# Two waits in place of one where four tiles share a k: the rounded input first, its remainder after

## The chip, the cores and the metric

The kernel runs on one core of a Trainium2 chip. The metric is the device time of one execution in microseconds (us); beside it stands a profile of one execution, with the start and duration of every instruction of each engine. The engines are TensorE (PE in the profile, its weight loads PEld), VectorE (DVE), ScalarE (ACT), GpSimd (POOL) and SyncE (SP, which issues the DMAs). They run side by side and wait for one another by semaphores.

## The reference

512 tokens of width 1024 go through two layers of a first block and one layer of a second block. All in float32:

```
first block, per layer:
  h = rms_norm(x, g_pre_mix) * (1 + sc_mix) + sh_mix          # gains and shifts from c @ w_ada
  u = h @ w_in -> x_m, z, glu_a, glu_b
  gated branch:  conv31(glu_a * sigmoid(glu_b)), group norm, silu
  mLSTM branch:  conv4(x_m), q, k, v, gates, chunked recurrence, head norm, sigmoid(z)
  x = x + gt_mix * rms_norm(concat(branches) @ w_out, g_post_mix)
  h = rms_norm(x, g_pre_mlp) * (1 + sc_mlp) + sh_mlp
  x = x + gt_mlp * rms_norm(square(relu(h @ w_ff1)) @ w_ff2, g_post_mlp)
second block, one layer:
  proj = rmsnorm(x) @ w_in_2 -> two attention branches (top-k by an index; sliding window), gates
  x = x + mix @ w_out_2
  x = x + square(relu(rmsnorm(x) @ w_up_2)) @ w_down_2
  result = rmsnorm(x)
```

The width of each MLP's hidden layer is 4096; every product above has 1024 or more rows of weights to sum over.

## The kernel before

A float32 product is made of three faster matmuls. Each operand is split in two: a part rounded to the matmul's format ("high") and what is left ("low", the remainder). A product is then high x high, low weights x high input, high weights x low input, all summed in one PSUM bank; the helper `product` (L2462 to L2466) issues these three. For weights, ScalarE makes the high part and GpSimd the low part, in a ring of four chunks of 512 rows by 256 columns that SyncE's queue loads in order: a chunk is loaded into its place in the ring when the semaphore `done` says that the matmuls on the chunk four before it have ended. For the input `h` of a stage, 8 tiles of 128 features by 512 tokens (index k), ScalarE writes the high tile and raises `hh_ready`, and VectorE then writes the low tile and raises `hs_ready`.

Output tiles of 128 by 512 stand in four PSUM banks in turn (`bank(o)` is `PB[o % 4]`). A bank may be written again when its tile has been taken out (`taken`; `wait_bank` waits for it). Most outputs are made in pairs of tiles: a chunk of four k for one tile, then for the other, then the second chunk (`use_pair`). The first four tiles behind a norm are made by `use_quad` instead: k is the outer loop, and the four tiles are worked in turn within it, so that the first matmuls can run while the later k of the input are still being made. A quad is 8 k x 4 tiles x 3 = 96 matmuls. There are 15: the first gated projection of each of the two layers, the first four hidden tiles of each of the four MLP groups in each layer, the first projection of the second block, and the first four hidden tiles of its four MLP groups. Before each k the quad waits once:

```
for k in range(NT):
    need(k)                       # hs_ready: the remainder of input tile k
    for m in range(4):
        ...
        if k == 0:
            wait_bank(pe, place, o + m)
        ins = product(...)        # three matmuls
        if kk == KC - 1:          # k = 3 and k = 7: done, for the ring and for the tile's reader
            ins.then_inc(done.sem, 1)
```

An MLP group (`mlp_group`, `token_group`) is one quad, two pairs, and then the second product of the MLP on these eight hidden tiles. Its hidden tiles are read as soon as they are done: ScalarE writes relu of the bank (L1134), VectorE multiplies the bank by that, which is the square, and so frees the bank (L1811); ScalarE rounds the square (L1149) and VectorE makes its remainder (L1803). The pair behind the quad starts with the bank of the quad's first tile. In the second block's MLP the second product has tokens in rows, and its four banks are added to the rows by VectorE (L2426); the next group's quad uses these banks. In the gated projections the first two tiles of a quad are taken out by ScalarE's sigmoid (L1222). In the second block the quad's tiles are turned by a rotary embedding: ScalarE swaps four times 32 rows out of the bank (L1414), VectorE multiplies the bank (L2230), which frees it; the index product follows the quad in the first of these banks.

Between a stage and the next one's norm (`boundary`) TensorE has only short sums and spreads to do; `keep_busy` adds matmuls there whose result nobody reads (L2549). VectorE's turn for tile t is: scaled value (L1752), the products for the next tile's residual (L1744, L1747), then the remainder of tile t (L1758, L1761 where nothing is added). ScalarE rounds the value as soon as it is there (L1119, L1121). In layer 0's first norm the instructions are L1686, L1119 and L1692.

Of the kernel before, what the change touches and what calls it, by code (L numbers as in the profile page):

```python
# [32 lines left out]
P = 128  # L33
T = 512
D = 1024
NT = D // P
# [22 lines left out]
KC = 4  # L59
# [5 lines left out]
I_GLU, I_XM, I_V, I_Q, I_K, I_GATE, I_Z, I_OUT, I_FF = 0, 16, 24, 26, 28, 30, 32, 40, 56  # L65
# [4 lines left out]
O_GLU, O_XM, O_V, O_Q, O_K, O_VT, O_Z, O_HEAD, O_OUTH, O_FF = 0, 16, 24, 32, 40, 48, 56, 64, 80, 88  # L70
# [83 lines left out]
class Plan:  # L154
# [9 lines left out]
    def split(self, i):  # L164

        return i + 1 - sum(g <= i for g in self.plain)
# [75 lines left out]
LAYER = layer_plan()  # L242
# [13 lines left out]
J_FF = J_OUT + 8  # L256

U_IQ, U_IK, U_AQ, U_AK, U_AV, U_BQ, U_BK, U_BV, U_MIX = 0, 4, 5, 9, 10, 11, 15, 16, 17
U_BR, U_OUT, U_FF = 41, 57, 65
# [51 lines left out]
SECOND = second_plan()  # L311
# [4 lines left out]
def program(nc, w, out):  # L316

    ctx = ExitStack()
    with ctx:
# [15 lines left out]
        SA, SB_, SC, SD = 0, SLOT, 2 * SLOT, 3 * SLOT  # L335
# [15 lines left out]
        def tile_r(slot, t):  # L351
            return region_r[:, slot + t * T:slot + (t + 1) * T]
# [3 lines left out]
        ring_low = sb("ring_low", [P, RING, KC, CW], F32R)  # L356
        ring_high = sb("ring_high", [P, RING, KC, CW], F32R)
# [159 lines left out]
        hh_ready = Signal(sem("h_high_ready"), 16)  # L517
        hs_ready = Signal(sem("h_split_ready"), 16)
# [96 lines left out]
        def chunk_slot(i):  # L615
            return i % RING
# [50 lines left out]
        def wait(eng, place, signal, n):  # L667
            eng.wait_ge(signal.sem, place.value(signal, n))
# [26 lines left out]
        def bank(o):  # L695
            return PB[o % 4]
# [1764 lines left out]
        def _(pe):  # L2461
            def product(out_ap, high, low, rhs_high, rhs_low, start, stop):  # L2462

                pe.matmul(out_ap, high, rhs_high, start=start, stop=False)  # L2464
                pe.matmul(out_ap, low, rhs_high, start=False, stop=False)  # L2465
                return pe.matmul(out_ap, high, rhs_low, start=False, stop=stop)  # L2466
# [25 lines left out]
                for kh in range(2):  # L2492
                    use_half(place, plan, i, o, slots, kh, need, amid if kh else None)

            def use_quad(place, plan, i, o, slots, need):

                for k in range(NT):
                    need(k)
                    for m in range(4):
                        c = i + 2 * (k // KC) + m // 2  # L2500
                        s, kk, at = chunk_slot(c), k % KC, m % 2 * P
                        if kk == 0 and m % 2 == 0:
                            wait(pe, place, low_ready, plan.split(c))
                        if k == 0:
                            wait_bank(pe, place, o + m)
                        ins = product(bank(o + m)[:], ring_high[:, s, kk, at:at + P], ring_low[:, s, kk, at:at + P],
                                      tile_r(slots[0], k), tile_r(slots[1], k), k == 0, k == NT - 1)
                        if kk == KC - 1:
                            ins.then_inc(done.sem, 1)

# [107 lines left out]

            def mlp_group(place, plan, i0, o0, k0, between=None, amid=None):
                h = Need(lambda k: wait(pe, place, hs_ready, 8 + k + 1))  # L2620
                use_quad(place, plan, i0, o0, (SA, SB_), h)
                for p in range(2, 4):
                    use_pair(place, plan, i0 + 2 * p, o0 + 2 * p, (SA, SB_), h)
                f = Need(lambda k: wait(pe, place, fs_ready, k0 + k + 1))
                for p in range(4):
                    use_pair(place, plan, i0 + 8 + 2 * p, o0 + NT + 2 * p, (SC, SD), f, amid if p == 3 else None)
                    if between is not None:
                        between(p)
# [13 lines left out]
            for l in range(LAYERS):  # L2642
# [13 lines left out]
                def normed(k):  # L2656
                    if l == 0 and k == 2:
                        first_sums(2)
                        first_sums(3)
                    if l == 0 and k == 3:  # L2660
                        first_columns_out(2)
                        first_columns_out(3)
                    wait(pe, place, hs_ready, k + 1)

                h = Need(normed)
                for p in range(4):
                    if p == 0:
                        use_quad(place, LAYER, I_GLU, O_GLU, (SA, SB_), h)
                    else:
                        use_pair(place, LAYER, I_GLU + 4 * p, o_glub(2 * p), (SA, SB_), h)  # L2670
                        use_pair(place, LAYER, I_GLU + 4 * p + 2, o_glua(2 * p), (SA, SB_), h)
                    if l == 0:
                        ada_columns(place, ADA_FIRST + p)
# [287 lines left out]
            for p, (col, n) in enumerate(PROJ[:P_GATE]):  # L2961
                o = FIRST_OF[p]
                if p == 0:
                    use_quad(place, SECOND, 0, o, (SA, SB_), need)
                elif p == 1:
                    pass
                elif n == CW and p < P_SCORES:
                    use_pair(place, SECOND, CHUNK_OF[p], o, (SA, SB_), need)
                elif n == CW:
                    for kh in range(2):  # L2970
                        turn = 4 * (p - P_SCORES) + 2 * kh
                        use_half(place, SECOND, CHUNK_OF[p], o, (SA, SB_), kh, need, lambda: score_pair(turn))
                        score_pair(turn + 1)
                else:
                    s = CHUNK_OF[p] % RING
                    high, low = (whole(ring[:, s, :, :], NT * n) for ring in (ring_high, ring_low))
                    wait(pe, place, low_ready, SECOND.split(CHUNK_OF[p]))
                    wait_bank(pe, place, o)
                    for k in range(NT):
                        need(k)  # L2980
                        ins = product(bank(o)[0:n, :], high[:, k * n:(k + 1) * n], low[:, k * n:(k + 1) * n],
                                      tile_r(SA, k), tile_r(SB_, k), k == 0, k == NT - 1)
                    ins.then_inc(done.sem, 1)
                if p == 3:
                    wait_taken(pe, place, U_IK)
                    for s in range(BLK):
                        ins = pe.transpose(PM[0][:, s * IH:(s + 1) * IH], ik_raw[HD:IK, s * P:(s + 1) * P],
                                           ident[HD:IK, HD:IK])
                    ins.then_inc(ik_sums.sem, 1)
                    pe.matmul(PM[1][0:HD, :], ones[0:HD, 0:HD], ik_raw[0:HD, :], start=True, stop=True).then_inc(ik_sums.sem, 1)  # L2990
                if p == 4:
                    pe.wait_ge(ik_squared.sem, 1)
                    pe.matmul(PM[2][0:HD, :], ones[0:HD, 0:HD], ik_tmp, start=True, stop=True).then_inc(ik_sums.sem, 1)
# [116 lines left out]

            def token_group(place, last=False):
                h = Need(lambda k: wait(pe, place, hs_ready, 8 + k + 1))
                use_quad(place, SECOND, J_FF, U_FF, (SA, SB_), h)
                for p in range(2, 4):
                    use_pair(place, SECOND, J_FF + 2 * p, U_FF + 2 * p, (SA, SB_), h)
                f = Need(lambda k: wait(pe, place, fs_ready, k + 1))
                for half in range(2):
                    for c in range(NT // 2):
                        i = J_FF + 8 + 4 * half + c
                        high, low = (whole(ring[:, chunk_slot(i), :, :], 2 * T) for ring in (ring_high, ring_low))  # L3120
                        wait(pe, place, low_ready, SECOND.split(i))
                        for s in range(BLK):
                            o = U_FF + NT + BLK * half + s
                            if c == 0:
                                wait_bank(pe, place, o)
                            for kk in range(2):
                                k = 2 * c + kk
                                f(k)
                                ins = product(bank(o)[:], tile_r(SC, k)[:, s * P:(s + 1) * P], tile_r(SD, k)[:, s * P:(s + 1) * P],
                                              high[:, kk * T:(kk + 1) * T], low[:, kk * T:(kk + 1) * T],  # L3130
                                              k == 0, k == NT - 1)
                            if last and half and c == NT // 2 - 1:
                                ins.then_inc(rows_done.sem, 1)
                            elif s % 2:
                                ins.then_inc(done.sem, 1)
# [28 lines left out]
```

## Time and profile before

| what | us |
|---|---|
| median of the runs | 2307.96 (2306.85 to 2312.73, 3 runs) |
| the profiled execution | 2303.62 |
| its span, first to last instruction | 2301.8 |
| TensorE busy | 2243.8, 97% of the span |
| VectorE, ScalarE, GpSimd busy | 1264.1, 987.9, 1129.9 |

In a timeline a row has the start in us from the span's beginning, the duration in us, the engine, the line, the operation with output and input, how many instructions are merged in the row, and in brackets the idle time of the engine before it with what ended that. Matmuls overlap: a matmul of 0.39 us is followed by the next after 0.23, so the distance of starts counts, and the end of a merged row of matmuls is a modelled one.

### The profile page before, as it was taken

What the parts mean: (1) busy time and instruction counts of PE and PEld (TensorE: products, weight loads), DVE (VectorE), ACT (ScalarE), POOL (GpSimd) and SP (SyncE); (2) the same over time, 40 slices, a digit from 0 to 9 for tenths busy, and PEclk for the clock granted to TensorE, in tenths of its full rate; (3) what the DMA queues carried; (4) which work ended last, traced back from release to release, by engine and by line L of the source; (5) the groups of instructions that cost most, each with busy time, mean ns of one, the idle gap of its engine ahead of it and who ended that gap; (6) DMA issues with size and microseconds to landing.
All of it is one profiled execution on the core that took longest, in us unless ns stands there. A gap on an engine that the chain in (4) does not pass through costs nothing.

```text
span 2301.8 us, 28928 instructions
## 1 busy us (share of the span) xinstructions
PE 2243.8 (97%) x10534; PEld 1770.3 (77%) x10534; DVE 1264.1 (55%) x2053; ACT 987.9 (43%) x1598; POOL 1129.9 (49%) x596
## 2 busy tenths in 40 slices
PE   7999999999999999999999999999999999999998
PEld 4886667788888888766688888887767678888886
DVE  4999846862542789995266122147676653221222
ACT  3368453232232334775234233143666653332332
POOL 2698733644434648885364444363422233444442
PEclk9999999899999999999999999999999999999999
DMA  8532204444455423221122332332221122332332
GB/s 314 174 92 74 66 24 146 164 151 151 164 165 173 165 73 92 92 76 46 46 83 78 96 100 91 100 95 76 83 64 56 56 83 94 99 100 87 104 94 90
DMA packets 206661, 240.38 MB, mean 104 GB/s; under 512 B 9762, under 2 KB 172378, under 8 KB 206554
## 3 DMA queue, kind: packets, MB, share of 16 engines
q1 hardware_dynamic: 206554, 238.97, 32.5%
q8 instruction: 65, 1.06, 0.2%
q14 instruction: 42, 0.34, 0.0%
HBM read 236.84 MB, written 2.10 MB: 104 GB/s over the span
## 4 chain that ended last, share of the span: by engine, by line
PE 51%; DVE 3%; POOL 2%; issue 1%; ACT 1%; DMA 0%; DVEq 0%; POOLq 0%; SPq 0%; ACTq 0%
PE product L2464 16%; PE product L2466 15%; PE product L2465 15%; DVE side L1852 1%; PE side L3005 1%; POOL ring_low L936 1%; PE product L3040 1%; POOL slot_f L967 1%; PE side L3025 1%; POOL slot_f L989 1%; PE product L2813 1%; PE side L2797 0%; PE side L2952 0%; DVE slot_f L1852 0%; PE side L2556 0%
## 5 line engine op out<-in xcount | busy, mean ns | idle before, releaser
L936 POOL TENSOR_TENSOR ring_low<-ring_f,ring_high 128x1024 fp32r<-128x1024 f32 (+1 forms) x349 | 846.9, 2431 | 1051.7 <-ACT ring_high L1062 1050.7
L2464 PE MATMUL product<-slot_r,ring_high 128*128 128x512 f32 (+1 forms) x2536 | 1009.8, 398 | 11.6 <-ACT slot_f L1260 4.1
L2466 PE MATMUL product<-slot_r,ring_high 128*128 128x512 f32 (+1 forms) x2536 | 991.1, 391 | 0.0
L2465 PE MATMUL product<-slot_r,ring_low 128*128 128x512 f32 (+1 forms) x2536 | 990.4, 391 | 0.0
L1062 ACT ACTIVATE ring_high<-ring_f 128x1024 fp32r<-128x1024 f32 (+1 forms) x349 | 367.7, 1056 | 706.7 <-DMA ring_f<-in_w_ff 335.6
L2464 PEld LDWEIGHTS product<-slot_r,ring_high 128*128 128x128 f32 (+1 forms) x2536 | 477.3, 188 | 143.0 <-issue 33.7
L2466 PEld LDWEIGHTS product<-slot_r,ring_high 128*128 128x128 f32 (+1 forms) x2536 | 477.2, 188 | 101.9
L2465 PEld LDWEIGHTS product<-slot_r,ring_low 128*128 128x128 f32 (+1 forms) x2536 | 477.8, 188 | 97.6 <-issue 1.9
L1811 DVE SCALAR_TENSOR_TENSOR va<-product,sqt 128x512 f32<-128x512 f32 x96 | 66.3, 692 | 351.6 <-ACT sqt L1134 350.3
L1852 DVE SCALAR_TENSOR_TENSOR side<-slot_f,cols,side 128x512 f32<-128x512 f32 x326 | 217.2, 746 | 0.0
L1829 DVE TENSOR_TENSOR slot_f<-product,slot_f 128x512 f32<-128x512 f32 x64 | 44.1, 690 | 181.4 <-PE product L2466 181.4
L1134 ACT ACTIVATE sqt<-product 128x512 f32<-128x512 f32 x96 | 57.1, 595 | 111.2 <-PE product L2466 110.3
L2464 PE MATMUL product<-ring_high,slot_r 128*128 128x512 f32 x256 | 99.6, 389 | 0.0
L2465 PE MATMUL product<-ring_high,slot_r 128*128 128x512 f32 x256 | 99.6, 389 | 0.0
L2466 PE MATMUL product<-ring_low,slot_r 128*128 128x512 f32 x256 | 99.6, 389 | 0.0
L2426 DVE SCALAR_TENSOR_TENSOR slot_f<-product,inv_cols,slot_f 128x512 f32<-128x512 f32 x32 | 22.7, 747 | 138.0 <-PE product L2466 138.0
L1649 DVE SCALAR_TENSOR_TENSOR side<-slot_f,cact,side 128x512 f32<-128x512 f32 x120 | 90.7, 756 | 6.2 <-DMA slot_f<-in_w_ada 1.2
L1803 DVE TENSOR_TENSOR slot_r<-va,slot_r 128x512 fp32r<-128x512 f32 x96 | 93.1, 979 | 0.3
L967 POOL TENSOR_TENSOR slot_f<-slot_f,sqt 128x512 f32<-128x512 f32 x60 | 80.4, 1361 | 10.6 <-ACT sqt L1174 10.6
L967 POOL TENSOR_TENSOR slot_f<-slot_f,va 128x512 f32<-128x512 f32 x60 | 82.4, 1395 | 1.3 <-ACT va L1174 1.3
L1098 ACT ACTIVATE slot_f<-slot_f 128x512 f32<-128x512 f32 x32 | 20.2, 630 | 109.5 <-DVE slot_f L2171 56.0
L1149 ACT ACTIVATE slot_r<-va 128x512 fp32r<-128x512 f32 x96 | 60.0, 625 | 3.8 <-DVE va L1811 2.9
(312 smaller groups left out, 2168.3 us busy)
## 6 DMA issues: line engine op xcount, KB each, us to landing
ring_f<-in_w_ff SPq DMA_DIRECT2D x128, 512.0 KB, 3.9
slot_f<-in_w_ada SPq DMA_DIRECT2D x48, 1024.0 KB, 7.1
ring_f<-in_w_in SPq DMA_DIRECT2D x96, 512.0 KB, 3.9
ring_f<-in_w_out SPq DMA_DIRECT2D x40, 512.0 KB, 3.4
ring_f<-in_w_up SPq DMA_DIRECT2D x32, 512.0 KB, 3.7
ring_f<-in_w_down SPq DMA_DIRECT2D x32, 512.0 KB, 3.6
slot_f<-in_x SPq DMA_DIRECT2D x4, 512.0 KB, 5.2
ring_f<-in_w_v SPq DMA_DIRECT2D x4, 512.0 KB, 3.7
```

What stands on the lines that cost most here:

```text
L936: pool.tensor_tensor(whole(ring_low[:, s, :, :], n), whole(ring_f[:, s, :, :], n), whole(ring_high[:, s, :, :], n).bitcast(F32), ALU.subtr ...
L967: pool.tensor_tensor(tile(SC, t), tile(SC, t), tap[u % 4], ALU.add).then_inc(tap_used.sem, 1)
L1062: act.activation(whole(ring_high[:, s, :, :], n), whole(ring_f[:, s, :, :], n), ACT.Copy).then_inc(high_ready.sem, 1)
L1134: act.activation(sqt[:, t % 2, :], bank(o0 + t)[:], ACT.Relu).then_inc(relu_ready.sem, 1)
L1149: act.activation(tile_r(SC, t), va[:, t % 2, :], ACT.Copy).then_inc(fh_ready.sem, 1)
L1649: ins = dve.scalar_tensor_tensor(ada_acc[:] if b and kk == 3 else PM[0][:], ada_raw(slot, b)[:, kk, :], c_col, PM[0][:], ALU.mult, ALU.add)
L1803: dve.tensor_tensor(tile_r(SD, t), va[:, t % 2, :], tile_r(SC, t).bitcast(F32), ALU.subtract).then_inc(fs_ready.sem, 1)
L1811: dve.scalar_tensor_tensor(va[:, t % 2, :], bank(o0 + t)[:], 0.0, sqt[:, t % 2, :], ALU.max, ALU.mult).then_inc(taken[(o0 + t) % 4].sem, 1)
L1852: ins = dve.scalar_tensor_tensor(sum_out, src(t, k, T), wk, sum_in, ALU.mult, ALU.add)
L2464: pe.matmul(out_ap, high, rhs_high, start=start, stop=False)
L2465: pe.matmul(out_ap, low, rhs_high, start=False, stop=False)
L2466: return pe.matmul(out_ap, high, rhs_low, start=False, stop=stop)
```

## The change

In `use_quad` the twelve matmuls of one k are put in another order. First come the eight that need only the rounded input, two for each of the four tiles; then a second wait; then the four on the remainder, one for each tile. The wait ahead of the eight is for the rounded tile (`hh_ready`), the second one for the remainder (`hs_ready`). The signal `done` is now given by the last four. The callers pass both waits; in the first projection of layer 0 the side matmuls that stood in the wait for k = 2 and k = 3 stay ahead of the first wait of the same k. Pairs, banks, the ring, the busy-keeping matmuls and all other engines' instructions are as before.

```diff
-            def use_quad(place, plan, i, o, slots, need):
+            def use_quad(place, plan, i, o, slots, high, split):
 
                 for k in range(NT):
-                    need(k)
+                    high(k)
                     for m in range(4):
                         c = i + 2 * (k // KC) + m // 2
                         s, kk, at = chunk_slot(c), k % KC, m % 2 * P
...
                             wait(pe, place, low_ready, plan.split(c))
                         if k == 0:
                             wait_bank(pe, place, o + m)
-                        ins = product(bank(o + m)[:], ring_high[:, s, kk, at:at + P], ring_low[:, s, kk, at:at + P],
-                                      tile_r(slots[0], k), tile_r(slots[1], k), k == 0, k == NT - 1)
+                        for part in (ring_high, ring_low):
+                            pe.matmul(bank(o + m)[:], part[:, s, kk, at:at + P], tile_r(slots[0], k),
+                                      start=k == 0 and part is ring_high, stop=False)
+                    split(k)
+                    for m in range(4):
+                        c = i + 2 * (k // KC) + m // 2
+                        s, kk, at = chunk_slot(c), k % KC, m % 2 * P
+                        ins = pe.matmul(bank(o + m)[:], ring_high[:, s, kk, at:at + P], tile_r(slots[1], k),
+                                        start=False, stop=k == NT - 1)
                         if kk == KC - 1:
                             ins.then_inc(done.sem, 1)
...
             def mlp_group(place, plan, i0, o0, k0, between=None, amid=None):
                 h = Need(lambda k: wait(pe, place, hs_ready, 8 + k + 1))
-                use_quad(place, plan, i0, o0, (SA, SB_), h)
+                use_quad(place, plan, i0, o0, (SA, SB_), lambda k: wait(pe, place, hh_ready, 8 + k + 1), h)
...
-                    wait(pe, place, hs_ready, k + 1)
-
-                h = Need(normed)
+                    wait(pe, place, hh_ready, k + 1)
+
+                h = Need(lambda k: wait(pe, place, hs_ready, k + 1))
                 for p in range(4):
                     if p == 0:
-                        use_quad(place, LAYER, I_GLU, O_GLU, (SA, SB_), h)
+                        use_quad(place, LAYER, I_GLU, O_GLU, (SA, SB_), normed, h)
...
-                    use_quad(place, SECOND, 0, o, (SA, SB_), need)
+                    use_quad(place, SECOND, 0, o, (SA, SB_), lambda k: wait(pe, place, hh_ready, k + 1), need)
...
-                use_quad(place, SECOND, J_FF, U_FF, (SA, SB_), h)
+                use_quad(place, SECOND, J_FF, U_FF, (SA, SB_), lambda k: wait(pe, place, hh_ready, 8 + k + 1), h)
```

## Rows read from the trace of the kernel before

**Rows 1.** The page: span, and TensorE's busy time, share and instructions.
```profile
span 2301.8 us, 28928 instructions
PE 2243.8 (97%) x10534; PEld 1770.3 (77%) x10534; DVE 1264.1 (55%) x2053; ACT 987.9 (43%) x1598; POOL 1129.9 (49%) x596
```

**Rows 2.** Stretches: us, each engine's busy us, granted clock, DMA share, GB/s.
```profile
1216.00:1222.00 6.00, 6.00 (x18) 3.53 (x18) 5.78 (x9) 1.38 (x2) 4.51 (x2) 0.83 0.00 0
1600.00:1610.00 10.00, 8.63 (x39) 6.01 (x38) 8.40 (x10) 8.22 (x15) 3.96 (x2) 1.00 0.38 107
1306.40:1393.40 87.00, 87.00 (x385) 72.08 (x384) 18.09 (x24) 25.60 (x33) 38.72 (x16) 1.00 0.31 96
```

**Rows 3.** Timeline: end of an MLP quad in layer 1, start of its pair.
```profile
1326.10 0.39 PE L2466 MATMUL product<-slot_r,ring_high 128*128 128x512 f32 x1
...
1326.53 1.28 ACT L1134 ACTIVATE sqt<-product 128x512 f32<-128x512 f32 x2 [3.11 <-PE product L2466]
...
1327.16 1.37 DVE L1811 SCALAR_TENSOR_TENSOR va<-product,sqt 128x512 f32<-128x512 f32 x2 [19.66 <-ACT sqt L1134]
...
1327.46 0.39 PE L2466 MATMUL product<-slot_r,ring_high 128*128 128x512 f32 x1
...
1328.37 0.39 PE L2464 MATMUL product<-slot_r,ring_high 128*128 128x512 f32 x1
```

**Rows 4.** Timeline: start of the first quad in layer 0.
```profile
28.91 2.83 PE L2549 MATMUL side<-ones,ident 128*128 128x512 f32 x6
31.97 0.50 PE L2464 MATMUL product<-slot_r,ring_high 128*128 128x512 f32 x1 [0.23 <-DVE slot_r L1692]
...
30.41 1.38 ACT L1119 ACTIVATE slot_r<-va,shift 128x512 fp32r<-128x512 f32 x2 [1.52 <-DVE va L1686]
...
31.16 0.75 DVE L1692 SCALAR_TENSOR_TENSOR slot_r<-va,shift,slot_r 128x512 fp32r<-128x512 f32 x1
```

**Rows 5.** Timeline of TensorE: start of the second block's first quad.
```profile
1579.40 2.96 PE L2549 MATMUL product<-ones,ident 128*128 128x512 f32 x6
1582.44 0.50 PE L2464 MATMUL product<-slot_r,ring_high 128*128 128x512 f32 x1
1582.78 0.39 PE L2465 MATMUL product<-slot_r,ring_low 128*128 128x512 f32 x1
```

**Rows 6.** Timeline: the index product behind that quad.
```profile
1605.91 0.42 PE L2464 MATMUL product<-slot_r,ring_high 128*72 128x512 f32 x1 [1.37 <-DVE va L2230]
...
1602.54 6.74 ACT L1414 ACTIVATE sqt<-product 32x512 f32<-32x512 f32 x11 [1.48 <-PE product L2466]
...
1605.08 0.69 DVE L2230 TENSOR_TENSOR va<-product,slot_f 128x512 f32<-128x512 f32 x1 [0.65 <-ACT sqt L1414]
```

**Rows 7.** Timeline of ScalarE: end of the first quad in layer 1.
```profile
847.06 1.09 ACT L1222 ACTIVATE slot_f<-product 128x512 f32<-128x512 f32 x2
```

**Rows 8.** Timeline: start of the third MLP group in the second block.
```profile
2116.93 0.39 PE L2464 MATMUL product<-slot_r,ring_high 128*128 128x512 f32 x1
...
2118.29 0.39 PE L2464 MATMUL product<-slot_r,ring_high 128*128 128x512 f32 x1
2118.52 0.39 PE L2465 MATMUL product<-slot_r,ring_low 128*128 128x512 f32 x1
...
2118.97 0.39 PE L2464 MATMUL product<-slot_r,ring_high 128*128 128x512 f32 x1
...
2117.13 1.41 DVE L2426 SCALAR_TENSOR_TENSOR slot_f<-product,inv_cols,slot_f 128x512 f32<-128x512 f32 x2 [1.31 <-PE product L2466]
```

**Rows 9.** Timeline: start of the first MLP quad in layer 1.
```profile
1215.90 3.80 PE L2549 MATMUL product<-ones,ident 128*128 128x512 f32 x6
1219.17 0.76 PE L2464 MATMUL product<-slot_r,ring_high 128*128 128x512 f32 x1
...
1216.94 0.69 ACT L1119 ACTIVATE slot_r<-side,shift 128x512 fp32r<-128x512 f32 x1 [2.30 <-DVE side L1752]
1219.64 0.69 ACT L1119 ACTIVATE slot_r<-side,shift 128x512 fp32r<-128x512 f32 x1 [2.02 <-DVE side L1752]
...
1218.20 0.74 DVE L1758 SCALAR_TENSOR_TENSOR slot_r<-side,shift,slot_r 128x512 fp32r<-128x512 f32 x1
```

**Rows 10.** Waits of TensorE: line, what it waited for, us in total, times, longest.
```profile
PE side L2739 <- DVE slot_f L1852: 5.0, 1, 5.0
```

**Rows 11.** Timeline of GpSimd: remainders of weights in the quad of rows 3.
```profile
1321.68 4.75 POOL L936 TENSOR_TENSOR ring_low<-ring_f,ring_high 128x1024 fp32r<-128x1024 f32 x2 [7.29 <-ACT ring_high L1062]
```

## The prediction

> **What bounds the kernel now.** I read the page first: the span is 2301.8 us, the profiled execution took 2303.62 us (1.8 us lie around the span), and TensorE is busy in 97% of it [rows 1]. That row alone doesn't say that TensorE sets the time, so I read the busy time by stage next: over one whole MLP group of layer 1, TensorE is busy for 87.00 of 87.00 us with 385 matmuls, 0.227 us from one to the next, while no other engine reaches half of that [rows 2]. In the twelve MLP groups, then, nothing hides a wait of TensorE: each microsecond lost there is lost at the end. Last I read the timeline at the five places where the change acts: inside a quad (the stretch of 96 matmuls that works four tiles in turn), at its end, at its start behind a norm, at its start in a later group, and in the second block.
>
> **What the change does at a quad's end, the main term.** It adds and removes no matmul: twelve per k before and after. It moves them. Before, the three products of tile 0 stand 1st to 3rd in each k, so at k = 7 tile 0 is finished by the 3rd of twelve; after, its last product is the 9th, those of tiles 1, 2 and 3 the 10th, 11th and 12th. Behind the quad stands the next pair, and its first matmul writes the bank of tile 0 again; it waits until ScalarE and VectorE have emptied it.
>
> That path stands in one timeline [rows 3]. The matmul that finishes tile 0 starts at 1326.10; ScalarE's relu starts at 1326.53 (0.43 later); VectorE's multiply, which frees the bank, at 1327.16 (0.63 later), and takes 0.69 (half of the 1.37 for two). From VectorE's end to TensorE it is 0.06 us: 31.16 + 0.75 = 31.91 against the start at 31.97 [rows 4]. So the bank is free 0.43 + 0.63 + 0.69 + 0.06 = 1.81 us after that start. The next pair begins at 1328.37, ten matmuls or 2.27 us behind: 0.46 us to spare, no wait now. After the change it stands four matmuls behind, 0.91 us; the bank comes 0.90 us too late. A TensorE that had to wait also needs 0.34 us to its second matmul (1582.44 to 1582.78 [rows 5]) in place of 0.23, which adds 0.11. One stall is 1.01 us. It comes in each MLP quad, four groups in each of two layers and four in the second block: 12 x 1.01 = **12.1 us**. Bounds of one stall: 0.90 if the slow restart isn't paid, 1.09 if VectorE's release takes 0.14 (1605.08 + 0.69 against 1605.91 [rows 6]) in place of 0.06; so 10.8 to 13.1.
>
> **Quads with another reader.** In the second block the quad is followed by the index product, which waits for the bank that the first rope empties: ScalarE starts on it at 1602.54, VectorE's multiply at 1605.08, TensorE at 1605.91 after 1.37 us of waiting [rows 6]. TensorE waits there already, so the six places by which tile 0 finishes later pass straight on: 6 x 0.227 = **1.4 us** (0 if a later wait of that stage absorbs it). In layer 1 the gated quad's first bank is freed by ScalarE's sigmoid alone, 0.55 us each (1.09 for two [rows 7]): 0.43 + 0.55 + 0.06 + 0.34 less the 1.13 that five matmuls take is **0.25 us**. In layer 0 eight side matmuls stand between quad and pair, and cover it.
>
> **A quad's start in a later group of the second block.** The four banks are now opened in places 1, 3, 5 and 7 in place of 1, 4, 7 and 10. In groups 2 to 4 the banks of tiles 2 and 3 are still being added up by VectorE: two adds from 2117.13 to 2118.54, while the quad starts at 2116.93 [rows 8]. Tile 3 was opened at 2118.97 (9 matmuls in), after them. Now its place comes at 2118.29 (6 in), and it may start at 2118.54 + 0.06 = 2118.60, its second matmul at 2118.94 in place of 2118.52: 0.42 us, the smaller wait of tile 2 included. Three times: **1.3 us**, 0 to 1.5. In layers 0 and 1 one add alone is open there and ends in time.
>
> **What the change is to win.** Behind a norm the quad may start with the rounded tile in place of the remainder: at 1219 ScalarE has it at 1216.94 + 0.69 = 1217.63, VectorE the remainder at 1218.20 + 0.74 = 1218.94, so 1.31 us are offered [rows 9]. But TensorE isn't free: the six busy-keeping matmuls before the quad run from 1215.90 for 3.80 us, to 1219.70, past both. Here the gain is nothing; the starts at 452 and 826 have the same picture (three in all). At 1582 the busy-keeping ends at 1579.40 + 2.96 = 1582.36 against a start at 1582.44: with the restart about 0.3 [rows 5]. At the very first quad it ends at 28.91 + 2.83 = 31.74 and the start is at 31.97; with the restart about 0.4 [rows 4], of which some may go into a wait of 5.0 us for VectorE later in layer 0 [rows 10]. Together **-0.7 us**, 0 to -1.6 (a second small wait at k = 4 of that quad could double its share). Inside these quads nothing more is to be won: the rounded tiles come 2.70 us apart (1216.94 and 1219.64 [rows 9]), the remainders with them, and TensorE needs 12 x 0.227 = 2.72 us for a k.
>
> **What costs nothing.** The waits for the rounded input are 8 in each of 15 quads, and in most they are met long before; the waits that stand at each k now leave no trace in the 0.227 us [rows 2]. I take 0, and 0.01 each, 1.2 us in all, as the upper end; a wait that is met can't shorten work, so 0 is the lower. The first chunk of the ring is released four matmuls later at k = 3 and k = 7, so SyncE's queue issues that load 0.9 us later, and the loads behind it in the queue, whose own chunks are freed at the 12th matmul as before, not at all. The two remainder chunks that hang on the first of these are made by 1321.68 + 4.75 = 1326.43 [rows 11], the first of them half-way, 4.3 us ahead of its use at 1328.37. That cover holds.
>
> **Sum.** 12.1 + 1.4 + 0.25 + 1.3 - 0.7 = 14.3 us on the profiled 2303.62, so 2317.9. The median of the runs shown is 2307.96, 4.3 above the profiled one; the same 14.3 on it gives **2322 us** (0.6% slower). Ends of all terms: 10.8 + 0 + 0 + 0 - 1.6 = 9.2 and 13.1 + 1.4 + 0.3 + 1.5 - 0 + 1.2 = 17.5, so 2317 to 2325.5; the three runs before lie from 2306.85 to 2312.73, so I widen it to 2316 to 2328.
>
> **Rivals.** (1) *The early start decides*: faster. Its place is the first k behind the five norms: 1.31 us at four of them and 0.8 at the first (30.41 + half of 1.38 against 31.91) are 6.0 us, 2302 us, if the busy-keeping were over before the rounded tile and the bank at the quad's end came in time; with stalls under 0.5 us each it would break even. For it: the remainder does come 1.31 us later. Against it: TensorE works through that gap [rows 4, 5, 9], and the bank's 1.81 us are four rows that the change doesn't touch. (2) *No difference*: the stall at the quads' ends is mostly hidden, some 0.3 us each, as where relu and multiply overlapped: 3.6 + 1.5 = 5 us, 2313. Against it: VectorE's multiply reads what the relu writes. (3) *Each new wait breaks the running stream*: 120 waits at the restart's 0.11 are 13 us more, 2335. Against it: the eight waits per quad that exist don't. (4) *The clock falls behind the stalls*. In the norm's gap the granted clock is 0.83 of full in 6 us, about 1 us lost [rows 2]; if each of the twelve stalls lost that, it were 12 us more, 2334. Against it: after the 1.37 us wait of the second block the clock stays at 1.00 through the stretch [rows 2, 6].
>
> [...] The trace shows a longer gap than those I expect without a fall, so I leave the sum by the rows.
>
> **Chances.** Forecast (2316 to 2328) 0.78; rivals 3 and 4 together 0.08; rival 2 and what lies like it within the bound 0.10; rival 1 0.04. A measurement here tells 0.3%, 6.9 us, from no change: faster is under 2301.0, slower over 2314.9. Rival 1 at its full price stops just short of that, so half of it counts as faster. Slower 0.86, same 0.12, faster 0.02.
>
> **What would show it.** In the profile after: twelve waits of TensorE of about 0.7 to 0.9 us on VectorE's multiply, at the first matmul of the pair behind each MLP quad; three short ones on the row adds; the index product's wait at about 2.7 us; the quads at 826 and 1219 starting where they did, directly behind the busy-keeping; the stretch of one MLP group of layer 1 at 88.0 in place of 87.0 us. No wait at the quads' ends, or a start over 1 us earlier behind a norm, would prove the forecast wrong; a clock under 1.00 in an MLP group would show rival 4.

## The result, and the profile after

The changed kernel takes 2324.13 us (median of 4 runs, 2322.87 to 2325.07) against 2307.78 us before (median of 4, 2306.85 to 2312.73): ratio 1.0071, 95% interval 1.0058 to 1.0084. It is 16.4 us slower, where 14.3 us and 2322 us were forecast. The span of the profiled execution grew by 19.3 us, more than the medians: the profiled execution of before, with 2303.62 us, lies below all four runs of before. Where in the trace the surplus stands is told below the table of terms.

The waits of TensorE after the change, with line, what it waited for, us in total, times and longest:

```profile
PE product L2464 <- DVE va L1811: 9.4, 12, 0.8
...
PE product L2464 <- DVE va L2230: 2.7, 1, 2.7
```

The first row is new. It counts twelve waits, one for each MLP quad, all on the multiply that frees the bank. The second row stood at 1.37 us before [rows 6] and has doubled.

The stretch of one MLP group of layer 1 in the changed kernel (us, then the busy us of PE, PEld, DVE, ACT, POOL, and the granted clock; the group of [rows 2]):

```profile
1311.30:1399.38 88.08, 87.34 (x386) 72.00 (x385) 18.00 (x24) 25.46 (x33) 38.68 (x16) 1.00 0.30 95
```

From this group's quad to the next it is 88.08 us (1311.52 to 1399.60) against 87.04 before (1306.61 to 1393.65). Of the 1.04 us between the two, 0.90 is the first matmul of the pair that comes late: the profile shows 0.74 us of that as idle, because a matmul lasts longer (0.39 us) than it is to the next one (0.23). The rest is the slow restart behind it, at full clock. The end of this quad, in the timelines of the three engines, answers [rows 3]:

```profile
1332.38 1.07 PE L2513 MATMUL product<-slot_r,ring_high 128*128 128x512 f32 x4
1334.18 0.50 PE L2464 MATMUL product<-slot_r,ring_high 128*128 128x512 f32 x1 [0.74 <-DVE va L1811]
1334.52 0.39 PE L2465 MATMUL product<-slot_r,ring_low 128*128 128x512 f32 x1
...
1332.80 1.08 ACT L1134 ACTIVATE sqt<-product 128x512 f32<-128x512 f32 x2 [3.94 <-PE product L2513]
...
1333.43 1.29 DVE L1811 SCALAR_TENSOR_TENSOR va<-product,sqt 128x512 f32<-128x512 f32 x2 [21.02 <-ACT sqt L1134]
```

Tile 0 is finished by the matmul that starts at 1332.38. Relu starts 0.42 us later, the multiply 0.63 after that, and TensorE goes on at 1334.18, 1.80 us after 1332.38: the same path as before, 1.81 in the prediction. What changed is that only three matmuls stand in between, so the wait shows. The second matmul follows after 0.34 us in place of 0.23.

The start of a later MLP group's quad in the second block answers [rows 8]:

```profile
2133.10 0.39 PE L2507 MATMUL product<-slot_r,ring_high 128*128 128x512 f32 x1
...
2133.78 0.39 PE L2507 MATMUL product<-slot_r,ring_low 128*128 128x512 f32 x1
2134.20 0.47 PE L2507 MATMUL product<-slot_r,ring_high 128*128 128x512 f32 x1
2134.51 0.40 PE L2507 MATMUL product<-slot_r,ring_low 128*128 128x512 f32 x1
2134.77 0.50 PE L2507 MATMUL product<-slot_r,ring_high 128*128 128x512 f32 x1
2135.10 0.39 PE L2507 MATMUL product<-slot_r,ring_low 128*128 128x512 f32 x1
...
2133.30 1.41 DVE L2426 SCALAR_TENSOR_TENSOR slot_f<-product,inv_cols,slot_f 128x512 f32<-128x512 f32 x2 [1.31 <-PE product L2466]
```

Tile 2 (2134.20) and tile 3 (2134.77) each start late, the latter 0.06 us after the second add ends at 2134.71. From the first matmul to the eighth it is 2.00 us, where 7 x 0.227 = 1.59 were needed: 0.41 us lost. Over the whole quad, from its first matmul to its 96th, it is 21.98 us in place of 21.54: 0.44 us. The view of waits has no row for these three starts; only the starts of the matmuls show them.

The start behind a norm, layer 1's first MLP quad, answers [rows 9]:

```profile
1220.36 3.19 PE L2556 MATMUL product<-ones,ident 128*128 128x512 f32 x6
1222.98 0.80 PE L2507 MATMUL product<-slot_r,ring_high 128*128 128x512 f32 x1
1223.62 0.40 PE L2507 MATMUL product<-slot_r,ring_low 128*128 128x512 f32 x1
...
1221.40 0.69 ACT L1119 ACTIVATE slot_r<-side,shift 128x512 fp32r<-128x512 f32 x1 [2.22 <-DVE side L1752]
```

The rounded tile is there at 1222.09, and TensorE still works on the six busy-keeping matmuls; the quad's first matmul follows directly behind them at 1222.98. Next to nothing is won.

The index product behind the second block's first quad answers [rows 6], with a stretch of 5 us from its first matmul on, after the change and then before:

```profile
1616.57 0.42 PE L2464 MATMUL product<-slot_r,ring_high 128*72 128x512 f32 x1 [2.73 <-DVE va L2230]
1616.83 0.39 PE L2465 MATMUL product<-slot_r,ring_low 128*72 128x512 f32 x1
1617.06 0.52 PE L2466 MATMUL product<-slot_r,ring_high 128*72 128x512 f32 x1
1617.38 0.63 PE L2464 MATMUL product<-slot_r,ring_high 128*72 128x512 f32 x1
1617.81 0.63 PE L2465 MATMUL product<-slot_r,ring_low 128*72 128x512 f32 x1
...
1616.57:1621.57 5.00, 5.00 (x15) 2.92 (x16) 4.13 (x7) 4.80 (x9) 0.00 (x0) 0.66 0.33 115
```

```profile
1605.91:1610.91 5.00, 5.00 (x22) 3.12 (x23) 4.11 (x7) 4.80 (x9) 0.00 (x0) 1.00 0.48 140
```

Here is a loss that the sum did not have. Behind the longer wait the granted clock falls: the mean is 0.66 in place of 1.00, the matmuls go from 0.23 to 0.43 us apart (the 1.2 GHz level), and TensorE gets 15 matmuls done in 5 us in place of 22. Seven matmuls at 0.227 us are 1.6 us.

### The profile page after: what moved, and what is told of

The parts are those of the page before. It is cut to its first block, busy times and chain, and to the rows that moved or that the text cites. A ratio compares the mean times of both kernels' runs of the same rounds, so it can differ in the third digit from the quotient of the medians.

```text
span 2321.1 us, 28928 instructions
## 1 busy us (share of the span) xinstructions
PE 2251.4 (97%) x10534; PEld 1771.3 (76%) x10534; DVE 1262.2 (54%) x2053; ACT 985.8 (42%) x1598; POOL 1129.3 (49%) x596
## 4 chain that ended last, share of the span: by engine, by line
PE 50%; DVE 4%; POOL 2%; issue 2%; ACT 2%; DMA 0%; DVEq 0%; POOLq 0%; ACTq 0%; SPq 0%
PE product L2464 13%; PE product L2466 12%; PE product L2465 12%; PE product L2507 6%; PE product L2513 3%; DVE side L1852 1%; PE side L3012 1%; POOL ring_low L936 1%; PE product L3047 1%; POOL slot_f L967 1%; PE side L3032 1%; POOL slot_f L989 1%; PE product L2820 1%; PE side L2804 0%; PE product L2556 0%
## 5 line engine op out<-in xcount | busy, mean ns | idle before, releaser
L936 POOL TENSOR_TENSOR ring_low<-ring_f,ring_high 128x1024 fp32r<-128x1024 f32 (+1 forms) x349 | 846.5, 2430 | 1071.0 <-ACT ring_high L1062 1070.6
L2464 PE MATMUL product<-slot_r,ring_high 128*128 128x512 f32 x2056 | 823.4, 400 | 22.0 <-DVE va L1811 9.4
L2466 PE MATMUL product<-slot_r,ring_high 128*128 128x512 f32 x2056 | 805.3, 392 | 0.0
L2465 PE MATMUL product<-slot_r,ring_low 128*128 128x512 f32 x2056 | 804.5, 391 | 0.0
L2464 PEld LDWEIGHTS product<-slot_r,ring_high 128*128 128x128 f32 x2056 | 387.6, 189 | 136.3 <-issue 41.6
L2466 PEld LDWEIGHTS product<-slot_r,ring_high 128*128 128x128 f32 x2056 | 387.4, 188 | 83.6 <-issue 0.6
L2465 PEld LDWEIGHTS product<-slot_r,ring_low 128*128 128x128 f32 x2056 | 387.9, 189 | 78.5 <-issue 2.0
L2507 PE MATMUL product<-slot_r,ring_high 128*128 128x512 f32 x480 | 189.7, 395 | 0.1
L2507 PE MATMUL product<-slot_r,ring_low 128*128 128x512 f32 x480 | 186.8, 389 | 0.0
L2513 PE MATMUL product<-slot_r,ring_high 128*128 128x512 f32 x480 | 128.3, 389 | 0.0
L2507 PEld LDWEIGHTS product<-slot_r,ring_high 128*128 128x128 f32 x480 | 90.1, 188 | 22.6 <-issue 3.1
L2507 PEld LDWEIGHTS product<-slot_r,ring_low 128*128 128x128 f32 x480 | 90.1, 188 | 19.4 <-issue 1.2
L2513 PEld LDWEIGHTS product<-slot_r,ring_high 128*128 128x128 f32 x480 | 90.1, 188 | 18.8
```

The source lines that it names most:

```text
L936: pool.tensor_tensor(whole(ring_low[:, s, :, :], n), whole(ring_f[:, s, :, :], n), whole(ring_high[:, s, :, :], n).bitcast(F32), ALU.subtr ...
L2507: pe.matmul(bank(o + m)[:], part[:, s, kk, at:at + P], tile_r(slots[0], k), start=k == 0 and part is ring_high, stop=False)
L2513: ins = pe.matmul(bank(o + m)[:], ring_high[:, s, kk, at:at + P], tile_r(slots[1], k), start=False, stop=k == NT - 1)
```

## The experiments

The theory: the price is at the quads' ends (and at three starts), where a bank comes late, and not in the order or the waits as such; and the early start wins little, because the busy-keeping matmuls run where it would. The main rivals: the new order or the new waits cost a little at every k; or the early start does win its 1.3 us at each norm and the rest costs more.

**The last k in the old order.**

```diff
                 for k in range(NT):
                     high(k)
+                    if k == NT - 1:
+                        split(k)
+                        for m in range(4):
...
+                            product(bank(o + m)[:], ring_high[:, s, kk, at:at + P], ring_low[:, s, kk, at:at + P],
+                                    tile_r(slots[0], k), tile_r(slots[1], k), False, True).then_inc(done.sem, 1)
+                        continue
                     for m in range(4):
```

> The changed kernel, but the last k of each quad is worked in the old order (tile by tile, three products each); k = 0 to 6 stay in the new order. Theory (the bank of tile 0 comes late at the quad's end): the twelve stalls of 1.0 us, the longer wait of the index product (1.4 us and the 1.5 us at half clock behind it) and the 0.3 us in layer 1 go, and only the 1.3 us at the starts of the second block's later groups stay, less about 0.7 us of earlier starts: 2308 us, ratio to before 1.000 (0.998 to 1.002), no wait of TensorE on the multiply at L1811. Rival (the new order or the new waits cost a little at every k): seven of eight k are unchanged, so seven eighths of the 16 us stay: 2322 us, ratio 1.006.

Measured: 2309.24 us, ratio 0.9998 (0.9988 to 1.0008). The waits on the multiply are gone, and the MLP group is back at its old length, in this stretch of the run:

```profile
1307.86:1394.90 87.04, 87.04 (x386) 72.07 (x385) 18.14 (x24) 25.69 (x33) 38.73 (x16) 1.00 0.31 96
```

The index product waits 1.4 us again and the clock behind it doesn't fall. With seven of eight k in the new order, no difference from before is left that the interval (0.1%, 2.3 us) could tell: the price is one of the last k. The late starts of the second block's three later groups remain in this run's trace (about 22.0 us from a quad's first matmul to its 96th, as in the changed kernel); their 1.3 us are too little for the medians.

**The waits alone.**

```diff
                 for k in range(NT):
-                    need(k)
+                    high(k)
+                    split(k)
```

> The kernel before, with the wait for the rounded input added in front of each k of each quad, ahead of the wait for the remainder; the order of the matmuls is the old one. Theory: a wait that is met costs nothing; 2307.8 us, ratio 1.000 (0.998 to 1.002), 0.227 us from matmul to matmul in the quads of the MLP groups, no row of TensorE waiting on L1811. Rival (each new wait breaks the running stream, 0.11 us each, 120 of them): 2321 us, ratio 1.006, gaps of 0.34 us at each k.

Measured: 2308.48 us, ratio 1.0002 (0.9993 to 1.0012). In the quads of the MLP groups that don't stand behind a norm no two matmuls are more than 0.23 us apart. A wait that is met costs nothing that can be seen.

**The order alone.**

```diff
                 for k in range(NT):
                     high(k)
+                    split(k)
                     for m in range(4):
...
-                    split(k)
```

> The changed kernel with both waits in front of the eight matmuls: the new order of the matmuls without an earlier start. Theory: the price is that of the order alone, and the earlier starts were worth only 0.7 us (0.9 us at the first quad, next to nothing behind the busy-keeping matmuls): 2325 us, ratio 1.007 (1.005 to 1.009), the same twelve waits on L1811 of 0.8 us. Rival (the earlier start does win its 1.3 us behind each norm, 6 us in all, and the order costs more than was seen): 2330 us, ratio 1.0097.

Measured: 2325.41 us, ratio 1.0076 (1.0059 to 1.0092), the twelve waits on the multiply at 9.4 us in all as in the changed kernel, and the index product's 2.7 us. This is the changed kernel within 0.05%, without any early start. By the medians the early start was worth 1.3 us, but each ratio is uncertain by 3 to 4 us, so this alone doesn't tell it from nothing or from a few us. The rival's 1.0097 lies just outside the interval.

**The new order only where it can win.** As the run with the last k in the old order; the quads of the second block's MLP groups wholly old.

```diff
-                use_quad(place, SECOND, J_FF, U_FF, (SA, SB_), lambda k: wait(pe, place, hh_ready, 8 + k + 1), h)
+                plain_quad(place, SECOND, J_FF, U_FF, (SA, SB_), h)
```

> As the run with the last k in the old order, and the quads of the second block's MLP groups wholly in the old order with one wait; so the new order stands at k = 0 to 6 of the quads of the two layers and of the second block's first projection. Theory: both prices are gone, and what the earlier start wins is left, 0.7 us: 2307.1 us, ratio 0.9997 (0.998 to 1.001), no waits on L1811, the four quads behind a norm starting when the busy-keeping matmuls end, as before. Rival (the earlier start wins its 1.3 us at four norms and 0.8 at the first): 2301.8 us, ratio 0.9974.

Measured: 2306.84 us, ratio 0.9996 (0.9986 to 1.0006); a second time, beside a later run,

> The new order in the five stages' quads at k = 0 to 6 with three busy-keeping products, again, on the chip of the run with two: 2307 us, ratio 0.9996 (0.9986 to 1.0006). Theory (the busy-keeping matmuls hide the early start): the run with two of them is 3 to 5 us below it. Rival (the difference between the two was that of the chips): less than 1.5 us.

2307.88 us, ratio 1.0000 (0.9991 to 1.0009). No difference from before, and not the rival's 0.9974: what is left of the change without its two prices is under what can be told.

**Fewer busy-keeping matmuls.** If these hide the early start, taking some away must set it free. First one product in place of three, in the kernel of the last experiment and in the kernel before:

```diff
-                keep_busy(PB[0], 3)
+                keep_busy(PB[0], 1)
```

> The kernel with the new order in the five stages' quads at k = 0 to 6 only (the fourth of the first experiments), and one busy-keeping product ahead of a quad in place of three (two matmuls in place of six), at the four norms behind a boundary. Theory (the early start was hidden by the busy-keeping matmuls): the quads at 452, 826, 1219 and 1582 start when the rounded tile is there, about 1.3 us earlier each where the busy-keeping now ends after it: 5 us less than with three, 2302 us, ratio 0.9975 (0.996 to 0.999). Rival (the busy-keeping matmuls pay for themselves: with fewer, the granted clock stays at half longer behind the norm): no gain or a loss, 2307 to 2314 us, ratio 0.9995 to 1.0025, half-clock stretches that reach into the quads.

Measured: 2305.96 us, ratio 0.9993 (0.9984 to 1.0001): less than expected.

> The kernel before, its quads in the old order with one wait, and one busy-keeping product in place of three at the same four norms. Theory: the quad waits for the remainder, which came 0.6 us before the busy-keeping ended at 826 and 1219 and when it ended at 452 and 1582, so about 1.3 us are won in all: 2306.5 us, ratio 0.9994 (0.998 to 1.001). Rival (fewer of them keep the clock at half longer): 2309 to 2314 us, ratio 1.0005 to 1.0025. Against the run with the new order and one busy-keeping product: by the theory 4 us slower, by the rival the same.

Measured: 2309.33 us, ratio 1.0001 (0.9991 to 1.0012): no gain. Why the first of the two won so little is in its timelines of TensorE and VectorE, at layer 1's first MLP quad:

```profile
1218.20 1.69 PE L2580 MATMUL product<-ones,ident 128*128 128x512 f32 x2
1220.15 0.49 PE L2515 MATMUL product<-slot_r,ring_high 128*128 128x512 f32 x1 [0.26 <-ACT slot_r L1119]
...
1238.41 1.07 PE L2521 MATMUL product<-slot_r,ring_high 128*128 128x512 f32 x4
1239.80 0.47 PE L2464 MATMUL product<-slot_r,ring_high 128*128 128x512 f32 x1 [0.32 <-DVE slot_r L1758]
...
1220.51 0.74 DVE L1758 SCALAR_TENSOR_TENSOR slot_r<-side,shift,slot_r 128x512 fp32r<-128x512 f32 x1
...
1238.90 0.75 DVE L1758 SCALAR_TENSOR_TENSOR slot_r<-side,shift,slot_r 128x512 fp32r<-128x512 f32 x1 [0.76 <-ACT slot_r L1119]
```

TensorE now starts on the rounded tile, 1.10 us before the remainder of tile 0 is done (1221.25). But the remainder of tile 7 comes at 1239.65 whatever TensorE does: VectorE's turn per tile is 2.70 us, TensorE's 2.72, so TensorE is still ahead of the remainders at the end. Up to k = 6 eight matmuls (1.81 us) stand ahead of the wait for the remainder and cover that lead. In the last k, which is in the old order here, the wait stands ahead of the first matmul: it could start at 1238.41 + 4 x 0.227 = 1239.32 and starts at 1239.80, with a slow restart behind it; some 0.5 us of the lead goes back. The rest of the expected gain isn't found in this stretch. The clock over the whole profiled execution is 0.983 against 0.986; it took 2308.30 us, more than the median of its kernel, and in the 10 us from 1699.60 on the granted clock is 0.56, where the kernel with three products has 0.83 behind the same wait. Why the median gained so little was not settled. In the second of the two runs the rival shows at one norm: the quad in the old order waits 2.2 us for the remainder and starts at 456.17, and over the next 4 us the granted clock is 0.58.

**Two in place of three**, in the kernel with the new order where it can win:

> As the first of this set, with two busy-keeping products in place of three (four matmuls in place of six). Theory: two matmuls of 0.43 to 0.85 us less at each of four norms, so 0.9 to 1.3 us each where the rounded tile is there in time: 4 us less than with three, 2303 us, ratio 0.998 (0.9965 to 0.9995). Rival (half clock): no difference, 2307 us, ratio 0.9995.

Measured: 2303.24 us, ratio 0.9983 (0.9974 to 0.9992). Then again, with its control, the kernel before with two in place of three:

> The new order at k = 0 to 6 in the five stages' quads with two busy-keeping products, a second time, on the chip of its control. Theory: 2304 us, ratio 0.9983 (0.9974 to 0.9992), as the first time. Rival (the first time was luck of the clock's state at the norms): ratio 0.9995 to 1.0005, 2307 us.

2306.02 us, ratio 0.9986 (0.9977 to 0.9995).

> The kernel before (old order, one wait), with two busy-keeping products ahead of a quad in place of three at the four norms behind a boundary. Theory (the new order is needed to use the time that one busy-keeping product less sets free): the quads at 452, 826, 1219 and 1582 still wait for the remainder, 0.6 us are won at 826 and 1219 and nothing at the others: 2306.8 us, ratio 0.9995 (0.9985 to 1.0005), 2 to 4 us above the run with both edits. Rival (the gain of the run with two busy-keeping products was that of the busy-keeping alone): the same as that run, 2304 us, ratio 0.9983.

2309.38 us, ratio 1.0005 (0.9996 to 1.0014). The two edits together win 0.14 to 0.17%, some 3 to 4 us, twice; neither wins alone. The timelines of TensorE at layer 1's first MLP quad show the difference, first with both edits, then with the busy-keeping edit alone:

```profile
1215.35 2.86 PE L2580 MATMUL product<-ones,ident 128*128 128x512 f32 x4
1217.64 0.80 PE L2515 MATMUL product<-slot_r,ring_high 128*128 128x512 f32 x1
1218.27 0.39 PE L2515 MATMUL product<-slot_r,ring_low 128*128 128x512 f32 x1
```

```profile
1216.86 3.02 PE L2549 MATMUL product<-ones,ident 128*128 128x512 f32 x4
1220.13 0.49 PE L2464 MATMUL product<-slot_r,ring_high 128*128 128x512 f32 x1 [0.25 <-DVE slot_r L1758]
1220.46 0.40 PE L2465 MATMUL product<-slot_r,ring_low 128*128 128x512 f32 x1
```

From the first busy-keeping matmul to the quad's second matmul it is 2.92 us with the new order, without a wait, and 3.60 us with the old one, which waits for the remainder. With six busy-keeping matmuls, in the kernel before, the quad's first matmul alone starts 3.27 us after the first of them (1219.17 less 1215.90) [rows 9], and the second 0.60 later: 3.87 us.

**A third order for the last k**, in the kernel with both edits (`last` issues the matmuls that its second argument names, for tile m):

```diff
...
+                        for m in range(2):
+                            last(m, rounded)
+                        split(k)
+                        for m in range(4):
+                            last(m, rest if m < 2 else rounded + rest).then_inc(done.sem, 1)
...
```

> As the run with two busy-keeping products, and the last k of the quads in a third order: the rounded products of tiles 0 and 1 (four matmuls), the wait for the remainder, the remainder products of tiles 0 and 1, then tiles 2 and 3 with three products each. Theory: tile 0 is finished by the fifth of twelve, eight matmuls (1.81 us) ahead of the next pair, which is what its bank needs, so no stall at the quad's end (0.1 us at most, with 0.1 for the restart); and the remainder of the last k is asked for 0.9 us later, so the waits of 0.2 to 0.6 us seen there with the old last k at 452 and 826 go: 1 us less than with the old last k, 2302 to 2303 us, ratio 0.998 (0.997 to 0.9992). Rival (the bank still comes late, 0.2 to 0.3 us in each of the eight quads of the two layers' MLPs): 2305 us, ratio 0.999.

Measured: 2306.63 us, ratio 1.0001 (0.9992 to 1.0010). The waits for the last remainder go, but tile 0 is now finished two matmuls later than in the old order, and by the medians that is enough to lose the gain (the interval touches that of the run with both edits, at 0.9992). In the MLP quads only the restart is paid (0.33 to the second matmul in place of 0.23). In the two others it costs more: 

```profile
850.38 0.47 PE L2464 MATMUL product<-slot_r,ring_high 128*128 128x512 f32 x1 [0.71 <-ACT slot_f L1222]
...
1605.77 0.43 PE L2464 MATMUL product<-slot_r,ring_high 128*72 128x512 f32 x1 [2.10 <-DVE va L2230]
...
1605.77:1610.77 5.00, 5.00 (x15) 2.93 (x16) 4.39 (x7) 4.77 (x9) 0.00 (x0) 0.66 0.28 89
```

The gated quad of layer 1 waits for the sigmoid, which starts at a time set by ScalarE's own work (from 846.33 to 849.64 it rounds weights twice and loads a table), and the index product waits 2.10 us with the half clock behind it. The old last k stays the best of the three.

## Why the prediction came out, step by step

| term | predicted us | in the trace |
|---|---|---|
| twelve stalls at the ends of MLP quads | 12.1 | 12.8: 1.03 to 1.11 each, from the quad's last matmul to the 30th of the pair behind it |
| three starts of later groups in the second block | 1.3 | 3 x 0.44 = 1.3 |
| index product | 1.4 | 1.35 (3.11 in place of 1.76 us between matmuls) |
| the clock behind the index product | 0 | 1.6 |
| the gated quad of layer 1 | 0.25 | 0.34 |
| earlier starts | -0.7 | -0.6: 0.9 at the very first quad, of which 0.3 goes into the 5.0 us wait of [rows 10]; nothing at 452, 826, 1219 and 1582 |
| sum | 14.3 | 16.8, and 16.4 by the medians |

The profiled executions lie 19.3 us apart, 2.5 more than this sum. The surplus stands outside the quads: 1.2 us at the second block's norm, and 1.3 us behind 1689 of the trace of before, ahead of the second block's MLP. At the norm stand twelve matmuls of a product, and in the changed kernel a stretch of half clock falls on most of them: from the first to the instruction behind the last it is 4.53 us (1575.71 to 1580.24) at a mean granted clock of 0.62, where before it was 2.96 us (1567.60 to 1570.56) at 1.00. The profile of the run with the waits alone, whose matmuls are in the old order, shows a shift of the same kind in both places, so the order isn't needed for them.

- **The stall at the quad's end** came as worked out: the path of 1.81 us measured 1.80, the restart 0.11. In the second block it was 1.07 rather than 1.01, and up to 0.04 more goes at the matmuls behind. That the order of the last k is the cause is shown by the first experiment, where the twelve waits go.
- **The waits and the ring** cost nothing, as said. The second experiment shows it for the waits. No run tests the ring by itself; TensorE's wait for a remainder of weights (L936) is 0.5 us in all, before and after.
- **The early start** was worth as little as forecast, for the reason given. The expected 0.3 us at 1582 didn't come: there the quad stood directly behind the busy-keeping matmuls in the changed kernel, because more half clock lay over them (0.84 granted from 1588.76 to 1592.14, 0.94 before from 1579.40 to 1582.78; 3.38 us in both from the first of them to the quad's second matmul). Together the starts missed by 0.1 us only, since the first quad won more (its wait at k = 4 went too). That the term came out is two misses that cancel, so luck.
- **The step that failed** is the clock. I set rival 4 aside with the words that the trace showed a longer gap than those I expected without a fall. For the twelve stalls that is so, and none of them shows a fall. But my own term for the index product made a wait of 1.37 + 1.36 = 2.7 us of one that was 1.37, and I put nothing behind it for the clock. It cost 1.6 us, the largest part of the 2.1 us by which the forecast was short; beside it stand the stalls, 12.8 in place of 12.1. The trace of before could have told: it has a wait of 2.2 us for ScalarE and one of 5.0 us [rows 10], and in the 5 us behind them the granted clock is 0.66 and 0.61.

```profile
PE side L2941 <- ACT slot_f L1449: 2.2, 1, 2.2
...
1699.02:1704.02 5.00, 4.02 (x16) 2.73 (x16) 4.26 (x13) 0.99 (x3) 0.00 (x0) 0.66 0.00 0
278.85:283.85 5.00, 5.00 (x37) 2.25 (x38) 1.99 (x3) 1.08 (x2) 3.57 (x4) 0.61 0.02 3
```

That the longer wait is what brings the fall is read from how the two go together at this place: the run with the order alone has the same wait of 2.7 us and the same fall, the third order has both with 2.1 us, and all runs with the old last k wait 1.4 us there (1.9 in one) and show no fall. The Trainium skill ("TensorE: Matmul & The Clock Gate", section "Why this matters for your kernels") warns of idle gaps between bursts of matmuls, because they bring the halved clock back. The gaps that it warns of are longer than the twelve waits of 0.7 to 0.8 us, which left the clock at 1.00, and longer than the 2.7 and 2.1 us behind which it fell here; there the measurement decides.

## What to carry to other kernels

When matmuls are put in another order, read first when each bank's last matmul now ends and who waits for that bank: a reader's chain that was hidden by the matmuls behind it comes into the open as soon as those stand ahead of it. An earlier start is worth nothing while something else, here matmuls that only keep the clock up, fills the time; then both must change together, and each alone shows no gain. Keep the order that hides the reader in the last step of the loop, and use the other where the input is late.

## What was not expected of the hardware

A single wait of 2.7 us of TensorE was followed by matmuls at 0.43 us, the 1.2 GHz level, and a mean granted clock of 0.66 over the next 5 us; twelve waits of 0.7 to 0.8 us left it at 1.00. No bound can be read from these runs: in the run with the third order a wait of 2.10 us was followed by the same fall, and one of 2.06 us, which ended at 969.05, by a clock of 1.00 over the next 5 us. Also, fewer busy-keeping matmuls ahead of a quad (four in place of six) cost nothing that can be seen: the run with both edits has a mean granted clock of 0.986 over its span, as before, and the kernel before with four of them a ratio of 1.0005 (0.9996 to 1.0014).
